# Down weights of the experts in GpSimd's DMA queue, gate/up weights in SyncE's

**Profile.** How to read it: one execution, slowest core, us unless ns; L and a number is a source line. 1 busy time by engine, 2 the same in 40 slices (tenths; PEclk the granted TensorE clock), 3 DMA queues, 4 the chain that set the end, 5 groups by cost and what they waited for, 6 DMA issues and landing times.

```text
span 1315.2 us, 15080 instructions
## 1 busy us (share of the span) xinstructions
PE 1229.2 (93%) x5720; PEld 517.4 (39%) x5721; DVE 400.7 (30%) x839; ACT 155.5 (12%) x261; POOL 49.3 (4%) x71
## 2 busy tenths in 40 slices
PE   5999999988999999999999999999999999999995
PEld 1334888864333333333333333333333333333331
DVE  2294331635622223222232222222222222322224
ACT  2221211532100000000010000000100000100001
POOL 4000000116000000000000000000000000000000
PEclk9889999888999999999999999999999999999999
DMA  9946412324599949999999999999997799999993
GB/s 338 415 158 266 182 65 97 132 69 192 216 420 429 429 166 429 429 428 427 430 429 428 428 429 430 428 429 429 429 429 334 324 430 429 427 429 430 427 427 156
DMA packets 39560, 454.17 MB, mean 345 GB/s; under 512 B 5657, under 2 KB 7769, under 8 KB 10257
## 3 DMA queue, kind: packets, MB, share of 16 engines
q1 hardware_dynamic: 37328, 447.77, 81.2%
q0 software_dynamic: 2208, 6.09, 1.5%
HBM read 452.77 MB, written 1.06 MB: 345 GB/s over the span
## 4 chain that ended last, share of the span: by engine, by line
PE 62%; DMA 29%; DVE 6%; issue 2%; ACT 1%; SPq 1%; DVEq 0%; ACTq 0%
DMA ring<-in_w_gate_up 27%; PE bank L1139 25%; PE bank L1169 11%; PE bank L777 6%; PE bank L826 5%; PE bank L1096 3%; DMA ring<-in_w_mod 2%; PE bank L1031 2%; PE bank L734 2%; PE bank L1004 1%; PE bank L1152 1%; PE bank L1105 1%; DVE sS L1610 1%; DVE sS L1607 1%; DVE sS L1604 1%
## 5 line engine op out<-in xcount | busy, mean ns | idle before, releaser
L1139 PE MATMUL bank<-ring,fB 128*64 128x512 f32 x2176 | 478.9, 593 | 19.4 <-DMA ring<-in_w_gate_up 18.0
L1139 PEld LDWEIGHTS bank<-ring,fB 128*64 128x64 f32 x2176 | 153.5, 137 | 324.8 <-issue 275.1
L1169 PE MATMUL bank<-ring,modrow 128*64 128x512 f32 x1088 | 246.7, 595 | 0.0
L1603 DVE TENSOR_SCALAR fB<-bank 128x512 f32<-128x512 f32 x34 | 23.5, 692 | 417.8 <-PE bank L1139 417.8
L1169 PEld LDWEIGHTS bank<-ring,modrow 128*64 128x64 f32 x1088 | 75.0, 136 | 134.0 <-issue 127.3
L694 ACT ACTIVATE sS<-fB 128x512 f32<-128x512 f32 x34 | 21.4, 631 | 894.0 <-DVE fB L1603 894.0
L777 PE MATMUL bank<-hA,ring 128*128 128x512 f32 (+1 forms) x192 | 70.9, 527 | 0.0
L1118 PE MATMUL bank<-modrow,fB 64*128 64x512 f32 x280 | 69.6, 615 | 0.8 <-DVE modrow L1623 0.8
L1096 PE MATMUL bank<-cB,fB 128*64 128x512 f32 x280 | 67.8, 605 | 1.0 <-DVE fB L1574 1.0
L826 PE MATMUL bank<-ring,hA 128*128 128x256 f32 x256 | 60.6, 399 | 0.0
L1593 DVE COPY fB<-bank 128x512 f32<-128x512 f32 x35 | 24.2, 692 | 101.5 <-PE bank L1105 101.5
(11 more groups left out here) (310 smaller groups left out, 838.1 us busy)
## 6 DMA issues: line engine op xcount, KB each, us to landing
ring<-in_w_gate_up SPq DMA_DIRECT2D x128, 2048.0 KB, 19.6
ring<-in_w_down SPq DMA_DIRECT2D x64, 2048.0 KB, 17.9
ring<-in_w_mod SPq DMA_DIRECT2D x24, 1024.0 KB, 19.8
ring<-in_w_in SPq DMA_DIRECT2D x12, 1024.0 KB, 8.7
ring<-in_w_out SPq DMA_DIRECT2D x4, 1024.0 KB, 8.1
gB<-mod_rows POOLq DMA_DIRECT2D x4, 512.0 KB, 5.6
hA<-in_b_moe POOLq DMA_DIRECT2D x3, 384.0 KB, 8.1
hA<-in_xT SPq DMA_DIRECT2D x1, 1024.0 KB, 6.6
```

The source lines that it names most:

```text
L1139: last = mm(b[64 * half:64 * half + 64, :], xg[:, k, :], w[:, col + 512 * half:col + 512 * half + 512], start=(first and k == 0), stop=(k ...
L1169: last = mm(bank[2][64 * half:64 * half + 64, :], actT[:, q, 64 * hh:64 * hh + 64], pair(GPAIR + hh)[:, q * 1024 + 512 * half:q * 1024 + 5 ...
```

**Timings so far.**

| what | us |
|---|---|
| median of 3 runs (1314.96 to 1317.01) | 1315.55 |
| the profiled execution's own time | 1316.99 |
| its span in the profile | 1315.2 |
| PE (TensorE matmul) busy, share of the span | 1229.2 (93%) |
| gate/up matmuls, L1139, 2176 | 478.9 |
| down matmuls, L1169, 1088 | 246.7 |
| first gate/up matmul | 339.6 |
| second job of one expert: gate/up weights issued late, at | 481.6, 1025.6 |
| end of the last gate/up matmuls (chain) | 1287.6 |
| start of the last job's down matmuls (chain) | 1293.2 |

**Computes.**

```python
def moe_ffn(h, w_router, b_router, w_gate_up, b_gate_up, w_down, b_down):
    logits = (h @ w_router + b_router).astype(jnp.float32)
    top_val, top_idx = lax.top_k(logits, TOP_K)
    gates = jax.nn.softmax(top_val, axis=-1).astype(h.dtype)
...
    def expert_block(args):
        e, toks, wts = args
        xb = h_pad[toks]
        gu = xb @ w_gate_up[e] + b_gate_up[e]
        gate, up = gu[:, :D_FF], gu[:, D_FF:]
        gate = jnp.minimum(gate, SWIGLU_LIMIT)
        up = jnp.clip(up, -SWIGLU_LIMIT, SWIGLU_LIMIT)
        glu = gate * jax.nn.sigmoid(SWIGLU_ALPHA * gate)
        y = ((up + 1.0) * glu) @ w_down[e] + b_down[e]
        return y * wts[:, None]
...
        x = x + g2 * f_lat.reshape(Bsz, L, D)
    return rmsnorm(x, final_norm)
```

**Change tried.** SP keeps the loads of pairs 0 to 3 of every expert. The loads of pairs 4 and 5 go to GpSimd, which has its own queue: those of expert 0 after the output projection, the others in a loop of its own with the same waits on last_jobs and moe_used. The semaphores that TensorE waits for, the slots and the sizes stay as they are.

```diff
--- before.py
+++ after.py
@@ -366,29 +366,18 @@
             for u in range(N_FRONT):
                 front_unit(u)
 
-            def expert_unit(i, gate_up, down):
-                src = gate_up[i] if i < GPAIR else down[i - GPAIR]
-                sp.dma_start(pair(i), src).then_inc(exp_loaded[i], 16)
-
-            for i in range(NPAIR):
-                if 2 * i < FSLOT:
-                    sp.wait_ge(*consumed(N_FRONT - FSLOT + 2 * i))
-                    sp.wait_ge(*consumed(N_FRONT - FSLOT + 2 * i + 1))
-                else:
-                    sp.wait_ge(S["mix_ready"], 2)
-                expert_unit(i, GU[0], DN[0])
-
-            def dyn(e):
-                return (GU[bass.ds(e, 1)].rearrange("e m p f -> (e m) p f"),
-                        DN[bass.ds(e, 1)].rearrange("e i p n -> (e i) p n"))
+            for i in range(GPAIR):
+                sp.wait_ge(*consumed(N_FRONT - FSLOT + 2 * i))
+                sp.wait_ge(*consumed(N_FRONT - FSLOT + 2 * i + 1))
+                sp.dma_start(pair(i), GU[0, i]).then_inc(exp_loaded[i], 16)
 
             sp.wait_ge(S["last_jobs"], 1)
             with sp.Fori(1, NE) as e:
-                g, d = dyn(e)
+                g = GU[bass.ds(e, 1)].rearrange("e m p f -> (e m) p f")
                 last = sp.value_load(int_last(e - 1), min_val=0, max_val=NJ - 1)
-                for i in range(NPAIR):
+                for i in range(GPAIR):
                     sp.wait_ge(S["moe_used"], NPAIR * last + (i + 1))
-                    expert_unit(i, g, d)
+                    sp.dma_start(pair(i), g[i]).then_inc(exp_loaded[i], 16)
             for t in range(NT):
                 sp.wait_ge(S["out_ready"], t + 1)
                 sp.dma_start(out[0, t * P:(t + 1) * P, :], x_tm[:, t, :]).then_inc(S["stored"], 16)
@@ -482,11 +471,21 @@
                     step.settle()
             nc.gpsimd.memset(stat[:, 31:32], 0.0).then_inc(S["bias_split"], 1)
             pool.wait_ge(S["op_done"], 8)
+            for i in range(GPAIR, NPAIR):
+                pool.dma_start(pair(i), DN[0, i - GPAIR]).then_inc(exp_loaded[i], 16)
             nc.gpsimd.iota(job_no, [[1, NJ + 1]], base=0, channel_multiplier=0,
                            allow_small_or_imprecise_dtypes=True).then_inc(S["slots_ready"], 1)
             nc.gpsimd.iota(slot_q.rearrange("p (q a s) -> p q a s", a=2, s=SLOTS),
                            [[SLOTS, T // SLOTS], [0, 2], [1, SLOTS]], base=0, channel_multiplier=0,
                            allow_small_or_imprecise_dtypes=True).then_inc(S["slots_ready"], 1)
+
+            pool.wait_ge(S["last_jobs"], 1)
+            with pool.Fori(1, NE) as e:
+                d = DN[bass.ds(e, 1)].rearrange("e i p n -> (e i) p n")
+                last = pool.value_load(int_last(e - 1), min_val=0, max_val=NJ - 1)
+                for i in range(GPAIR, NPAIR):
+                    pool.wait_ge(S["moe_used"], NPAIR * last + (i + 1))
+                    pool.dma_start(pair(i), d[i - GPAIR]).then_inc(exp_loaded[i], 16)
 
 
         @block.scalar
```

**Estimate beforehand.** From 340 us on the kernel computes or loads: jobs take 27.55 us at TensorE's pace, an expert's weights 29.4 us at 428 GB/s. Lost landing order costs 9 us at two run ends: 1315.5 + 2 x 9 = about 1334 us, range 1318 to 1342.

**Outcome.** Slower: a run takes 1.7% more time than it did.

The kernel became slower: 1338.31 us median of four runs (1335.56 to 1338.91) against 1315.26 us (four runs), a ratio of 1.0169 (95% interval 1.0153 to 1.0185). That is 23 us between the medians and 22 us by the ratio. The profiled execution took 1335.56 us, the fastest of the four, with a span of 1333.9 us, 18.7 us above the span of before.

The account below looks back on a forecast made before the run.

Parts of the forecast that it names:

- The DMA engines are full, so no rate can be won.: Expert weight loads: DMA share is already 1.01 at 428 GB/s, and the change removes no byte and no matmul.
- The way to a faster kernel, more bandwidth from two queues: Rival: two queues together move more than 428 GB/s, every job runs at 27.55 us, giving 1290 us; chance of faster 0.08.
- The queues share and do not wait for each other.: SP's and GpSimd's queues: at half bandwidth two down pairs take 19.6 us, so gate/up pairs land up to 9.8 us later.
- Paid once for each run of jobs, not for each expert.: Runs of jobs ending at the DMA pace: an estimated 9 us lost once per run, since the engines stay full.
- Only runs that end at the load pace count.: Cost falls by the second double job near 1010 us and at the kernel's end, an estimated 9 us each.
- The size, 2 x 9 us.: At two run ends the gate/up pairs land an estimated 9 us later, added to 1315.5 us.
- What sets how much.: At the ends of runs at DMA pace: each pays an estimated 9 us; jobs before lose about 1.85 us of lead.

**Why the prediction was right.**

The main cause of the 22 us is that the down pairs, in a queue of their own, share the DMA bandwidth with gate/up pairs which are needed earlier. A run of jobs below means the jobs up to the next expert that gets a second job, or up to the end; there are three. Each run begins with a lead, the time by which an expert's last gate/up pair lands before its first use. The sharing makes that pair land later, and each run so costs TensorE 4 to 9 us (4.0, 6.0 and 8.0 us in the profiled execution). The number that shows it best: with two queues for the last five experts alone the kernel took 7.4 us more (1324.58 against 1317.18 us), with two queues for five experts in the middle nothing more (1317.06 us).

- **The DMA engines are full, so no rate can be won.** Right. They moved 428 GB/s before and after, and 429 GB/s with GpSimd feeding all experts from 1 on in one queue. The way to a faster kernel, more bandwidth from two queues, did not come about. The Trainium skill, "DMA: Bandwidth & Descriptors", section "Issuing engines are not separate DMA queues", says that transfers started by several engines run on the same 16 DMA engines and interleave; the trace agrees, with 426 GB/s while both queues were busy.
- **The queues share and do not wait for each other.** Right, on thin evidence (small transfers that landed in 6 to 7 us beside a backlog of 21 us). From 1290 to 1297 us, while both had work, GpSimd's queue moved 1.57 MB and SP's 1.39 MB: a little more than the half that was assumed. The Trainium skill, same page, section "Queues, rings and completion order", has each DMA engine go round the queues that have work, packet by packet, which is what these two numbers look like.
- **Paid once for each run of jobs, not for each expert.** Right. The five experts at the end against the five in the middle show it. Putting order back for experts 4, 22 and 31, by holding their down pairs until the last gate/up pair had landed, points the same way: it brought back 10.8 us between the medians. The same edit at experts 12, 17 and 27 brought back none (1340.09 us), but there TensorE also waited up to 5.4 us for held down pairs, so that by itself it proves little.
- **Only runs that end at the load pace count.** Wrong. The prediction had no term for the run that ends at the first double job, and 4.0 us were lost there. In the kernel before that run ended with a lead of 4.6 us: the last gate/up pair of expert 4, issued at 436.9 us, landed 19.1 us later, at 456.1 us, and was first used at about 460.7 us. After the change the same pair took 26.0 us to land, 6.9 us more than before and so more than the lead.
- **The size, 2 x 9 us.** The sum, 18 us, met the 18.0 us of the one trace, by luck, as its terms did not: the trace has 4.0, 6.0 and 8.0 us. The measured median lies 4.3 us above the forecast of 1334 us. The 9 us were worked out as if both down pairs landed ahead of the last gate/up pair. At the end the second one landed behind it, at 1306.1 against 1302.5 us, and of their 4.19 MB 3.65 MB had been moved by then, which is 8.6 us of the engines' time. At the second double job the cost is no single number: with order kept for the last expert alone, which is the changed kernel up to there, the same stretch lost 8.6 us in its trace.
- **What sets how much.** The prediction took the end of a run alone to be what counts. It left out that lateness is given back at 1.85 us a job at most, the difference of the load pace (29.4 us) and TensorE's (27.55 us). With order kept for the last expert alone the kernel gained 3.4 us and not 8, since the job before the last was late already.

The median lies some 3 us above the profiled execution of the changed kernel, and why is not settled. The traces show one candidate. In the stretch at the load pace ahead of the second double job, jobs of the changed kernel often come in a beat of three, 27.5, 28.3 and 32.3 us apart, 88.1 us together, which is three times 29.4. What a run of jobs costs depends on where the beat stands when it ends: in the kernel with order kept for the last expert alone the way from job 4 to job 23 (counted from 0, the first jobs of the two experts that have two) took 552.6 us and ended on a step of 30.6 us, in the profile of the change 549.9 us with a last step of 28.3 us. These 2.7 us are as large as what is to be explained. Whether the slower runs are of that kind was not seen.

**What to carry to other kernels.**

When the DMA engines are full, as here at 428 GB/s, a second queue adds no bandwidth; it gives up the order of landing, and what is needed late takes its share from what is needed now. Keep transfers that feed one consumer in one queue in the order of use; SP's and GpSimd's did equally well here, and no run had its second queue on a third engine. The price is about the time of the data let in ahead, less the lead, once for each stretch that ends with less lead than that. Two queues for a few jobs cost nothing when enough jobs in order follow: look at where stretches end, not at how many transfers are moved.

**What the runs showed of the hardware.**

GpSimd's queue is as fast as SP's for 2 MB transfers: 396 MB through it, at 429 GB/s, for a total within 0.03 to 0.28% of the kernel before, though an issue takes GpSimd 0.53 us and SP 0.33 us.

In the changed kernel the first packets of a down pair came late: the pair was issued at 1286.62 us, but from 1286 to 1290 us only SP's queue moved data.

Waits of TensorE for a load, of 2.1 us and more, mostly had an effect beyond their length. After the wait of 2.12 us that ended at 463.56 us the same 16 matmuls took 5.31 us and not 3.68; the granted clock over 463.6 to 466.8 us was 0.50, the level of 1.2 GHz, and over 467 to 470 us 1.00 again, that of 2.4 GHz. In the changed kernel five of its seven waits of 2.1 to 2.9 us were followed by such a stretch; after the other two, of 2.57 and 2.82 us, and after all waits of 1.7 us and less it stayed at 1.00. With two queues for the last five experts this struck the last job itself. Windows of that kernel from 1275 to 1308 us:

```profile
1275.00:1288.00 13.00, 10.51 (x50) 3.30 (x46) 0.93 (x3) 0.00 (x0) 0.63 (x2) 0.98 1.01 429
1288.00:1298.00 10.00, 9.11 (x27) 2.78 (x28) 2.90 (x5) 1.69 (x2) 0.10 (x1) 0.68 0.15 66
1298.00:1308.00 10.00, 10.00 (x50) 3.74 (x50) 2.85 (x7) 0.42 (x2) 0.00 (x0) 1.00 0.01 2
```

There the 16 matmuls after a wait of 2.83 us took 6.65 us, 3.0 us of that kernel's 7.4. Of the 4.0 us lost by job 4 in the changed kernel, 5.31 - 3.68 = 1.6 us are of this kind, and the wait itself, 2.1 us, is most of the rest. What such a stretch costs inside a run at the load pace was not isolated: the beat of three with one of them in it took 88.1 us, no more than three loads take.
